# The second group's choice of experts: the low halves of the weights made by VectorE instead of GpSimd

**Trace summary.** The page is one execution under the profiler, slowest core; times in us unless marked ns, Lnnn a source line. Parts: engine busy times, 40 slices in busy tenths (PEclk is TensorE's granted clock), DMA queues, the critical chain, the costliest instruction groups (busy, mean ns, idle before and its releaser), DMA issues. The chain is left out here.

```text
span 4059.9 us, 42454 instructions
## 1 busy us (share of the span) xinstructions
PE 3142.9 (77%) x15530; PEld 2633.8 (65%) x15530; DVE 3043.1 (75%) x5181; ACT 1062.9 (26%) x1527; POOL 1961.8 (48%) x1293
## 2 busy tenths in 40 slices
PE   5876976339848354997579999999489788898888
PEld 4855866329727243886567778777377677777666
DVE  2244326955557667987769999999999788898998
ACT  2243223012223212111222322323166322222221
POOL 0100003034444453775478787778412366666665
PEclk8976997769976656998889999999799899999999
DMA  3401422056655555998588888888555799999998
GB/s 107 116 10 53 116 75 74 11 192 235 224 214 188 178 185 175 364 358 307 189 275 280 271 268 270 269 265 280 197 211 214 285 390 388 391 391 390 388 388 328
DMA packets 348029, 965.30 MB, mean 238 GB/s; under 512 B 33562, under 2 KB 110410, under 8 KB 344486
## 3 DMA queue, kind: packets, MB, share of 16 engines
q0 software_dynamic: 158016, 573.26, 39.7%
q1 hardware_dynamic: 170894, 355.17, 25.9%
q10 hardware_dynamic: 18912, 34.17, 2.2%
HBM read 886.52 MB, written 76.41 MB: 237 GB/s over the span
## 5 line engine op out<-in xcount | busy, mean ns | idle before, releaser
L2218 POOL DMA_INDIRECT a_rows<-in_v,a_row_of x544 | 795.6, 1462 | 743.7 <-DVE a_row_tiles L2249 521.0
L2218 POOL DMA_INDIRECT a_rows<-in_u_rows,a_row_of x544 | 731.2, 1344 | 595.3 <-DVE a_row_hid L2247 385.0
L2247 DVE CUSTOM_DVE_ANT_0 a_rows<-a_rows,a_row_tiles 128x1024 f32<-128x1024 f32 x544 | 690.4, 1289 | 108.1 <-DMA a_rows<-in_u_rows,a_row_of 87.8
L2249 DVE SCALAR_TENSOR_TENSOR a_row_tiles<-a_rows,a_row_hid,a_row_tiles 128x1024 f32<-128x1024 f32 x416 | 694.6, 1670 | 69.4 <-DMA a_rows<-in_v,a_row_of 57.5
L91 PE MATMUL ps<-b_x_act_high,b_x_v_high 128*128 128x512 f32 x1024 | 419.2, 409 | 122.8 <-DVE x_act_low L2365 122.8
L91 PE MATMUL ps<-b_hd_high,b_wq_high 128*128 128x512 f32 (+1 forms) x1152 | 445.7, 387 | 57.3 <-POOL b_wq_low L1793 56.3
L92 PE MATMUL ps<-b_hd_low,b_wq_high 128*128 128x512 f32 (+1 forms) x1152 | 439.9, 382 | 0.0
L93 PE MATMUL ps<-b_hd_high,b_wq_low 128*128 128x512 f32 (+1 forms) x1152 | 439.6, 382 | 0.0
L92 PE MATMUL ps<-x_act_low,b_x_v_high 128*128 128x512 f32 x1024 | 413.1, 403 | 0.0
L93 PE MATMUL ps<-b_x_act_high,x_v_low 128*128 128x512 f32 x1024 | 412.5, 403 | 0.0
L1793 POOL TENSOR_TENSOR b_wq_low<-b_wq_raw,b_wq_high 128x1024 fp32r<-128x1024 f32 x128 | 323.6, 2529 | 15.5 <-ACT b_wq_high L1818 13.0
(11 more groups left out here) (546 smaller groups left out, 6410.2 us busy)
## 6 DMA issues: line engine op xcount, KB each, us to landing
b_x_v_raw<-in_v SPq DMA_DIRECT2D x128, 512.0 KB, 14.0
b_wq_raw<-in_u SPq DMA_DIRECT2D x112, 512.0 KB, 4.8
gates<-b_gm_out SPq DMA_DIRECT2D x16, 2048.0 KB, 8.8
b_x_g<-gates SPq DMA_DIRECT2D x32, 1024.0 KB, 23.5
b_x_act_raw<-kept SPq DMA_DIRECT2D x128, 256.0 KB, 11.8
kept<-b_kept_act ACTq DMA_DIRECT2D x112, 256.0 KB, 5.2
a_wg_raw<-in_w_m SPq DMA_DIRECT2D x24, 512.0 KB, 3.6
b_wg_raw<-in_w_m SPq DMA_DIRECT2D x24, 512.0 KB, 6.7
```

The lines of the kernel that those rows point to most:

```text
L2218: pool.indirect_dma_start(m.rows[:, s % ROWS, :], None, src, bass.IndirectOffsetOnAxis(ap=m.row_of[:, t, k:k + 1], axis=0)).then_inc(r.loa ...
L2247: dve.tensor_tensor_reduce(row, row, sums, 1.0, 0.0, ALU.mult, ALU.add, hid[:, t, k:k + 1]).then_inc(r.used, 1)
L2249: dve.scalar_tensor_tensor(sums, row, hid[:, t, k:k + 1], sums, ALU.mult, ALU.add).then_inc(r.used, 1)
```

**Timings so far.**

- median of 3 runs: 4068.05 us (4064.91 to 4077.58)
- the profiled execution's own time: 4061.72 us
- its span in the profile: 4059.9 us
- TensorE busy, of the span: 3142.9 us, 77%
- VectorE busy: 3043.1 us, 75%
- GpSimd busy: 1961.8 us, 48%
- ScalarE busy: 1062.9 us, 26%
- granted TensorE clock, mean: 0.871

**Computes.**

```python
q = (xb @ wq).astype(jnp.float32).reshape(P_BLOCK, P_HEADS, 2, half)
s1 = jnp.einsum('thd,nd->thn', q[:, :, 0], k1f)
s2 = jnp.einsum('thd,nd->thn', q[:, :, 1], k2f)
v1, i1 = lax.top_k(s1, P_TOPK)
v2, i2 = lax.top_k(s2, P_TOPK)
cand = (v1[..., :, None] + v2[..., None, :]).reshape(P_BLOCK, P_HEADS, P_TOPK * P_TOPK)
cidx = (i1[..., :, None] * P_NKEYS + i2[..., None, :]).reshape(P_BLOCK, P_HEADS, P_TOPK * P_TOPK)
sc, sel = lax.top_k(cand, P_TOPK)
eidx = jnp.take_along_axis(cidx, sel, axis=-1)
gate = jax.nn.softmax(sc, axis=-1)
hid = jnp.einsum('thkd,td->thk', u_tab[eidx], xb, preferred_element_type=jnp.float32)
act = (jax.nn.gelu(hid, approximate=False) * gate).astype(xb.dtype)
return jnp.einsum('thk,thkd->td', act, v_tab[eidx])
```

**Patch.** In the second group VectorE makes the low half of each job (`splits`), and GpSimd's program there is one loop that gathers all rows of the stage. VectorE's subtractions stand in its program order before the row jobs of the same part of a turn, two jobs ahead of the turn that TensorE works beside it (`SPLIT_AHEAD`). In the first group, where `count_u` is 0, GpSimd still subtracts.

```diff
--- before.py
+++ after.py
@@ -1672,6 +1672,7 @@
     NEGK = -3e38
     RING = 3
     AHEAD = 2
+    SPLIT_AHEAD = 2
 
 
     TURNS = 2 * HEADS
@@ -1681,6 +1682,7 @@
             turns[n].append(("u", e))
             e += 1
     jobs = [("q", 0)] + [job for turn in turns for job in turn]
+    through = [1 + sum(len(turn) for turn in turns[:n + 1]) for n in range(TURNS + 1)]
     nt, width = m.tk.nt, m.tk.w
     tiles = [(i, m.tk.rows(i)) for i in range(nt)]
     start = r.done
@@ -1793,15 +1795,11 @@
                     pool.tensor_tensor(w[1][:, j % RING], raw[:, j % 2], w[0][:, j % RING].bitcast(F32),
                                        ALU.subtract).then_inc(w_low, 1)
 
-                split(0)
-                j = 1
-                for n, turn in enumerate(turns):
-                    a, z = upto(n - 2), upto(n - 1)
-                    for i in range(len(turn)):
-                        split(j)
-                        j += 1
-                        gather_rows(pool, m, d, r, a + (z - a) * (i + 1) // len(turn))
-                    gather_rows(pool, m, d, r, z)
+                if c.count_u:
+                    gather_rows(pool, m, d, r, upto(TURNS - 1))
+                    return
+                for j in range(len(jobs)):
+                    split(j)
 
             @block.scalar
             def _(act):
@@ -1872,6 +1870,16 @@
             @block.vector
             def _(dve):
                 n_seq = 0
+                n_split = 0
+
+                def splits(target):
+                    nonlocal n_split
+                    while c.count_u and n_split < min(target, len(jobs)):
+                        j = n_split
+                        dve.wait_ge(w_high, j + 1)
+                        dve.tensor_tensor(w[1][:, j % RING], raw[:, j % 2], w[0][:, j % RING].bitcast(F32),
+                                          ALU.subtract).then_inc(w_low, 1)
+                        n_split += 1
 
                 def step(ins):
                     nonlocal n_seq
@@ -1884,6 +1892,8 @@
 
                 def row_jobs_beside(slot, part):
 
+                    a, z = through[slot] + SPLIT_AHEAD, through[slot + 1] + SPLIT_AHEAD
+                    splits(a + int((z - a) * part + 1e-6))
                     a, z = upto(slot - 1), upto(slot)
                     while r.done < a + int((z - a) * part + 1e-6):
                         row_job(dve, m, r)
@@ -1893,6 +1903,7 @@
                         step(dve.memset(x, 0))
                 step(dve.tensor_copy(iota[:], m.const[:, C_IOTA:C_IOTA + TOPK]))
                 after(0)
+                splits(through[0] + SPLIT_AHEAD)
                 while r.done < upto(-1):
                     row_job(dve, m, r)
```

**Forecast.** TensorE was taken to bound the stage at 777 us; 13 us of new waits make it 790 us, 44 less than before. This gave 4024 us for the kernel, with a range of 4000 to 4060 us.

**After the run.** New time over old: 0.9864, so faster.

| | before | after |
|---|---|---|
| median | 4071.95 us (4064.91 to 4077.58, 4 executions) | 4016.2 us (4015.87 to 4016.71, 4 executions) |
| span of the profiled execution | 4059.9 us | 4014.1 us |
| the stage: start of its first to start of its last matmul with `b_hd_low` | 2054.0 to 2882.1 us: 828.1 us | 2058.0 to 2841.6 us: 783.6 us |
| VectorE busy, whole span | 3043.1 us | 2956.4 us |
| GpSimd busy, whole span | 1961.8 us | 1629.0 us |

The ratio of the times is 0.9864, with a 95% interval of 0.9846 to 0.9882: the kernel is faster by 1.4%. The two profiled executions differ by 45.8 us, of which 44.5 lie in the stage. The profiled execution of before was one of its quicker ones; with the medians the gain is 56 us.

The account below looks back on a forecast made before the run.

Parts of the forecast that it names:

- VectorE gets back what the subtraction cost it: Second group's choice of experts: row operations return to their last-stage times, 195 us, and small operations give some 30 more.
- VectorE is charged 155 us for the low halves: Same stage: 128 subtractions move to VectorE at 1.211 us each, adding 155 us to an engine without idle time.
- The net: VectorE in the stage: about 70 us less to do, from some 813 us busy to some 740.
- TensorE then sets the bound: Same stage: TensorE at 777 us, not VectorE at 740, limits it; with new waits the stage takes 790 us.
- 834 - 57 = 777 us at the clock it had: TensorE's stage time: the 834 us span less its 57 us of first-matmul waits, at an unchanged clock.
- 13 us were left for new waits: Same stage: 13 us allowed because VectorE and TensorE now hand work to each other in program order.
- The strongest way to slower: VectorE waits for scores at 16 turns, 8 us each; stage 868 us, kernel about 4102; chance of slower 0.11.
- The gain forecast for the stage: Second group's choice of experts: 790 us instead of 834, 44 less, with later stages untouched.

**Why the prediction was right.**

The main cause, shown by runs: GpSimd's subtraction, which reads two tiles in SBUF, makes VectorE's operations with two SBUF inputs stand still, and VectorE set the pace of the stage. Where 128 such subtractions on tiles of GpSimd's own, for which nobody waited, were added to the changed kernel, it took 4132.7 us (one execution) instead of 4016.2; where memsets that kept GpSimd busy even longer stood in their place, 4042.4. With the idle subtractions on GpSimd and VectorE's low halves cut to 8 elements, nearly the load of the kernel before, it took 4065.2 us, 0.12% less than the kernel before beside it. With GpSimd's own subtractions cut to 8 elements in the kernel before, and its order left, it took 4001.2 us. Moving GpSimd's subtractions two jobs ahead, and nothing else, brought nothing (4074.7 us beside 4065.6). Two meetings of the engines in the kernel before show how it looks; first GpSimd's timeline (start, duration in us), then VectorE's:

```profile
2415.49 2.37 POOL L1793 TENSOR_TENSOR b_wq_low<-b_wq_raw,b_wq_high 128x1024 fp32r<-128x1024 f32 x1
...
2421.19 2.40 POOL L1793 TENSOR_TENSOR b_wq_low<-b_wq_raw,b_wq_high 128x1024 fp32r<-128x1024 f32 x1
```

```profile
2415.12 3.83 DVE L2249 SCALAR_TENSOR_TENSOR a_row_tiles<-a_rows,a_row_hid,a_row_tiles 128x1024 f32<-128x1024 f32 x1
2418.88 0.08 DVE L1906 MATCH_VALUE_LOAD b_idx<-b_top,b_sc 128x8 f32 x1
...
2420.82 3.86 DVE L2249 SCALAR_TENSOR_TENSOR a_row_tiles<-a_rows,a_row_hid,a_row_tiles 128x1024 f32<-128x1024 f32 x1
```

Both row additions end 1.09 us after GpSimd's subtraction ends, not much under the 1.27 us that one takes by itself: nearly all of their work comes behind it. The Trainium skill, "SBUF — State Buffer", section "Who interferes with whom", says that a VectorE instruction with two SBUF inputs contends with a GpSimd instruction that reads SBUF, not with one that only writes it, and that the port pair they share is an exclusive lock. The traces agree: 3.83 us beside a GpSimd subtraction and 1.27 us beside memsets, which read nothing. The same section says that `tensor_reduce` never contends on trn2. The traces agree: the reduce of 1536 columns took a mean of 1748 ns both before and after, and in the kernel before two of them in a row took 3.41 us in all around a GpSimd subtraction of 2.35 us.

How VectorE's lost time reached TensorE in the kernel before is read from rows. GpSimd's low halves stood in one program with its gathers, and a gather waits until VectorE has freed its row; so a slow VectorE held the gathers, these the low halves behind them, and these TensorE (56.3 us of waits). GpSimd's gathers of that stage:

```profile
L2218 POOL DMA_INDIRECT a_rows<-in_v,a_row_of x176 | 258.8, 1470 | 104.1 <-DVE a_row_tiles L2249 75.8 <-issue 26.4
L2218 POOL DMA_INDIRECT a_rows<-in_u_rows,a_row_of x78 | 103.2, 1323 | 41.4 <-DVE a_row_hid L2247 24.8 <-issue 15.0 <-DVE a_row_tiles L2249 1.0
```

The place behind the gathers was thus part of the path. In the run of 4001.2 us, where it was left and the hold was gone, TensorE waited for no low half after the first; GpSimd's own time was cut there too, and no run parts the two.

Point by point:

- VectorE gets back what the subtraction cost it, estimated at 195 us for the two row operations and 30 for the small ones. Right. The additions of a row went from 2.209 to 1.266 us and the products from 1.657 to 1.212, together 173 x 0.943 + 79 x 0.445 = 198 us. The additions of the top values (826 to 418 ns, 42 of them) gave 17 us, and the subtraction before the exponential, 96 columns wide, fell from a median of 2922 ns to 240, 16 us for the 7 in the stage (mean 2544 ns before).
- VectorE is charged 155 us for the low halves. Right: 128 took 154.7 us. The net was put at 70 us less work, from 813 us to some 740. The trace has VectorE busy 802.2 us from 2050 to 2884 us and not 813; in the stage it went from 799.4 to 720.7 us, 79 less, and over the whole span 87 less.
- TensorE then sets the bound, and the stage goes from 834 to 790 us. Right in kind and in size: its last product came 40.5 us earlier after a start 4 us later, with TensorE 99.5% busy from 2190 us on. The term "834 - 57 = 777 us at the clock it had" was wrong in both of its parts, and they nearly cancelled; that it came so close is luck. Of the 57.3 us of waits, 20.6 are one wait that ended with the stage's first matmul at 2053.6 us, mostly ahead of the stage; such a wait is there after the change too (18.2 us). From first to last product the stage took 828.1 us with 36.7 us of waits, so some 791 us at that clock. But with the waits gone TensorE's granted clock was 1.00, which is its 2.4 GHz, where most stretches had shown 0.97 or 0.98, and with the subtractions cut to 8 elements the stage took 769.7 us. So of the 58.4 us between 828.1 and that floor, 36.7 were waits and some 22 the slower pace that went with them: TensorE was busy 791.9 us of the stage before, and 769.5 us of it in that run.
- 13 us were left for new waits. Measured are 28.8 - 18.2 = 10.6 us after the first product, and the stage lies 14 us above its floor. The largest part is one place: VectorE makes the first low halves, then does 16 rows' work in one go, from 2070.8 to about 2094 us, and its next low half starts at 2095.83 us; TensorE stands 6.1 us, and its granted clock from 2090 to 2100 us is 0.71, so that some matmuls run at the lower of its two levels, 1.2 GHz: one takes 0.80 us, against 0.40 just before. VectorE's rows and TensorE's, kernel after:

```profile
2095.83 1.21 DVE L1880 TENSOR_TENSOR b_wq_low<-b_wq_raw,b_wq_high 128x1024 fp32r<-128x1024 f32 x1
```

```profile
2090.60 0.40 PE L93 MATMUL ps<-b_hd_high,b_wq_low 128*128 128x512 f32 x1
2097.09 0.80 PE L91 MATMUL ps<-b_hd_high,b_wq_high 128*128 128x512 f32 x1 [6.10 <-DVE b_wq_low L1880]
```

  With GpSimd still making low halves in its old order, but of 8 elements and with no work for VectorE, that pause was not there and the kernel took 4001.2 us. VectorE's 155 us, at the place in its order where the change puts them, thus cost 15 us; the rest fits into what it has free beside TensorE.
- The strongest way to slower, VectorE in order waiting at each turn for scores and TensorE behind it, at 8 us a turn, did not come. VectorE waited 25.6 us in all for scores, in 7 waits. It had some 7% of its time free, and low halves two jobs ahead covered the turns' change: from 2190 us on TensorE hardly paused.
- The time: 4024 us predicted, 4016.2 measured. The gain forecast for the stage, 44 us, is that of the profiled pair (44.5 us). The 8 us between are those of two baselines: the 44 us were read from an execution of 4061.7 us and taken off the median of 4068. Off 4061.7 they give 4018. The kernel before scatters over 22 us, while the kernel after repeats within 1 us.

Two things stay open. One is why one subtraction of GpSimd held VectorE about 1.8 us in the kernel before and 1.2 us when it was idle work. The rows give a part of it: an idle one is shorter by itself (1.89 us at the least, against 2.35), and it was more often GpSimd that was held (58 of 126 idle ones took over 0.1 us more than the median, against 28 of 125 in the kernel before). When each starts beside VectorE's operations depends on what releases it; no run varied that.

The other is how much of the 56 us is GpSimd's time itself, and not the hold. Memsets that took 351 us of GpSimd made the changed kernel 26 us slower by late gathers alone, with the low halves on VectorE; in the kernel before, where GpSimd had 324 us of subtractions, VectorE waited 27 us for rows, and after the change 4. No run has the load of the kernel before with memsets in place of its subtractions.

**What to carry to other kernels.**

Before work is given to GpSimd to relieve a full VectorE, add to its price what it takes from VectorE: here 324 us of subtractions on GpSimd held VectorE about 230 us, and VectorE itself does them in 155. Look for one VectorE operation at two mean times in stages with and without a reading GpSimd operation; that pair of rows prices the move. Memsets and the issue of gathers on GpSimd showed no such cost here, though the memsets delayed the gathers behind them and made the kernel 26 us slower.

**What the runs showed of the hardware that was not expected.**

- The width of the VectorE operation hardly matters to what it can lose. One of 8 columns took from 0.133 to 2.533 us, one of 96 columns 0.24 and 2.92 us, one of 1024 columns 1.27 and 3.83 us.
- A meeting goes against either engine. At 2415 and 2421 us above it went against VectorE: its record starts 0.37 us before GpSimd's and still all but 0.18 us of the 1.27 stands behind, while GpSimd's subtraction kept to 2.37 and 2.40 us. At 2196 and 2226 us of the same trace VectorE kept to its own time and GpSimd's subtraction took 3.01 and 2.90 us, against a median of 2.41:

```profile
2195.85 1.19 DVE L2247 CUSTOM_DVE_ANT_0 a_rows<-a_rows,a_row_tiles 128x1024 f32<-128x1024 f32 x1
...
2225.49 1.25 DVE L2249 SCALAR_TENSOR_TENSOR a_row_tiles<-a_rows,a_row_hid,a_row_tiles 128x1024 f32<-128x1024 f32 x1
```

```profile
2196.29 3.01 POOL L1793 TENSOR_TENSOR b_wq_low<-b_wq_raw,b_wq_high 128x1024 fp32r<-128x1024 f32 x1
...
2226.11 2.90 POOL L1793 TENSOR_TENSOR b_wq_low<-b_wq_raw,b_wq_high 128x1024 fp32r<-128x1024 f32 x1
```

  GpSimd's record starts 0.44 and 0.62 us behind VectorE's there. Of the meetings of this stage in which a subtraction began during a row operation, GpSimd lost all with a distance of 0.66 us or more and, but for one, none under 0.43 us; between, either lost. The Trainium skill, "SBUF — State Buffer", section "SBUF: two separate sides", says that whichever starts first gets the ports for the whole instruction. By the recorded starts the trace agrees for the later starts of GpSimd and differs for the earlier ones; a record may begin before the instruction takes the port, and no run here can tell.
- A conversion with one input can be held as well: a 192-column conversion from integer to bf16 on VectorE took 2.42 us beside an idle subtraction of 1.90 us on GpSimd, in the run with idle subtractions and full low halves; in the kernel before all 8 of them took 0.26 us.
- 366 memsets on GpSimd of 0.96 us each lengthened no row operation on VectorE (1.273 and 1.214 us), but GpSimd's time delayed its gathers enough for 68 us of waits.
